# Six transformer layers on one core: modulation loads and units placed earlier, and matmuls of constants added at the ends of attentions

**Profiler page.** The page is one execution under the profiler, slowest core; times in us unless marked ns, Lnnn a source line. Parts: engine busy times, 40 slices in busy tenths (PEclk is TensorE's granted clock), DMA queues, the critical chain, the costliest instruction groups (busy, mean ns, idle before and its releaser), DMA issues.

```text
span 2205.4 us, 44603 instructions
## 1 busy us (share of the span) xinstructions
PE 2105.9 (95%) x17278; PEld 1998.8 (91%) x17278; DVE 1566.6 (71%) x2508; ACT 1155.0 (52%) x2157; POOL 0.2 (0%) x4
## 2 busy tenths in 40 slices
PE   7899999998999999999999999999998999999999
PEld 6788899987888999898999887999887999898999
DVE  6586688765857887666888666888776885666554
ACT  4455455544555555665455555555565554655443
POOL 0000000000000000000000000000000000000000
PEclk9999999999999999999999999999999999999999
DMA  5465499845544998643999534799634996642665
GB/s 150 122 165 155 144 306 313 263 116 132 154 144 150 318 311 259 173 128 92 291 315 308 153 116 134 232 314 312 170 88 144 306 314 202 170 124 88 196 193 153
DMA packets 546490, 436.50 MB, mean 198 GB/s; under 512 B 27680, under 2 KB 472264, under 8 KB 546248
## 3 DMA queue, kind: packets, MB, share of 16 engines
q1 hardware_dynamic: 545208, 433.16, 65.0%
q10 hardware_dynamic: 1168, 1.77, 0.3%
HBM read 433.82 MB, written 1.05 MB: 197 GB/s over the span
## 4 chain that ended last, share of the span: by engine, by line
PE 79%; DVE 10%; ACT 5%; DMA 3%; issue 1%; DVEq 1%; SPq 1%; ACTq 0%
PE bank L732 13%; PE bank L734 12%; PE bank L733 12%; PE acc L732 8%; PE acc L733 7%; PE acc L734 7%; PE bank L953 2%; DVE w_lo L1957 2%; ACT w_hi L1406 2%; PE bank L1275 1%; DVE head_work L1907 1%; PE bank L802 1%; PE bank L801 1%; PE bank L805 1%; PE bank L963 1%
## 5 line engine op out<-in xcount | busy, mean ns | idle before, releaser
L1406 ACT ACTIVATE w_hi<-wslot 128x1024 fp32r<-128x1024 f32 x606 | 630.0, 1056 | 479.8 <-PE acc L734 186.5
L732 PE MATMUL bank<-h_hi,w_hi 128*128 128x256 f32 x2784 | 785.0, 282 | 12.7 <-DVE w_lo L1957 4.9
L734 PE MATMUL bank<-h_hi,w_lo 128*128 128x256 f32 x2784 | 771.0, 277 | 0.0
L733 PE MATMUL bank<-h_lo,w_hi 128*128 128x256 f32 x2784 | 770.8, 277 | 0.0
L1957 DVE TENSOR_TENSOR w_lo<-wslot,w_hi 128x1024 fp32r<-128x1024 f32 x412 | 494.4, 1221 | 179.2 <-ACT w_hi L1406 178.3
L732 PEld LDWEIGHTS bank<-h_hi,w_hi 128*128 128x128 f32 x2784 | 523.9, 188 | 28.5 <-DVE w_lo L2047 10.2
L733 PEld LDWEIGHTS bank<-h_lo,w_hi 128*128 128x128 f32 x2784 | 524.2, 188 | 2.2 <-issue 1.7
L734 PEld LDWEIGHTS bank<-h_hi,w_lo 128*128 128x128 f32 x2784 | 524.0, 188 | 0.0
L732 PE MATMUL acc<-mid_hi,w_hi 128*128 128x256 f32 x1120 | 315.5, 282 | 7.3 <-DVE mid_lo L2499 4.1
L733 PE MATMUL acc<-mid_lo,w_hi 128*128 128x256 f32 x1120 | 309.8, 277 | 0.0
L734 PE MATMUL acc<-mid_hi,w_lo 128*128 128x256 f32 x1120 | 309.6, 276 | 0.0
(11 more groups left out here) (295 smaller groups left out, 3033.6 us busy)
## 6 DMA issues: line engine op xcount, KB each, us to landing
wslot<-in_ada_w_dram SPq DMA_DIRECT2D x192, 512.0 KB, 5.9
wslot<-in_ffn_w_gate_dram SPq DMA_DIRECT2D x88, 512.0 KB, 4.9
wslot<-in_ffn_w_up_dram SPq DMA_DIRECT2D x88, 512.0 KB, 5.5
wslot<-in_ffn_w_down_dram SPq DMA_DIRECT2D x88, 512.0 KB, 4.3
wslot<-in_w_in_dram SPq DMA_DIRECT2D x72, 512.0 KB, 5.3
wslot<-in_sb_w_in_dram SPq DMA_DIRECT2D x48, 512.0 KB, 4.8
wslot<-in_w_ffn_gate_dram SPq DMA_DIRECT2D x44, 512.0 KB, 5.0
wslot<-in_w_ffn_up_dram SPq DMA_DIRECT2D x44, 512.0 KB, 5.6
```

The costliest lines, as they stand in the source:

```text
L732: pe.matmul(dst, w_hi[:, w, cols], hi, start=start, stop=False, skip_group_check=True)
L733: pe.matmul(dst, w_hi[:, w, cols], lo, start=False, stop=False, skip_group_check=True)
L734: return pe.matmul(dst, w_lo[:, w, cols], hi, start=False, stop=stop, skip_group_check=True)
L1406: return act.activation(dst, src, ACT.Copy)
```

**Old kernel.**

| what | before |
|---|---|
| time, median of 3 runs (lowest, highest) | 2203.46 us (2201.32, 2204.95) |
| profiled execution: time, span | 2207.14 us, 2205.4 us |
| busy: PE, DVE, ACT | 2105.9 us (95%), 1566.6 us (71%), 1155.0 us (52%) |
| mean granted clock of TensorE | 0.991 |
| moved by DMA | 436.50 MB, mean 198 GB/s |
| longest wait at a stick-breaking attention's end (PE L870 for pt) | 1.9 us |

**Task.**

```python
c_act = jax.nn.silu(c)
for i in range(DEPTH_2):                     # 4 layers
    mod = c_act @ ada_w[i] + ada_b[i]        # ada_w[i]: 1024 x 6144
    sh1, sc1, g1, sh2, sc2, g2 = [m[:, None, :] for m in jnp.split(mod, 6, axis=-1)]
    h = modulate(rms_norm_2(x, norm_gain[i, 0]), sh1, sc1)
    ...                                      # y: attention of this layer
    x = x + g1 * y
    h = modulate(rms_norm_2(x, norm_gain[i, 1]), sh2, sc2)
    x = x + g2 * swiglu(h, ffn_w_gate[i], ffn_w_up[i], ffn_w_down[i])
```

**Change tried.** In a feed-forward block the four loads of the first modulation block are issued ahead of all other loads of the block's first two steps, and VectorE does the first two of its units before step 0, the other two in step 1; from then on every step holds two units (before, the units began in step 1, with four in step 2). In the attentions `keep_warm(b, n)` issues n matmuls of constant tables into a bank that nothing reads afterwards: eight at the end of each stick-breaking attention, nine at the end of the block-selecting and of the sliding-window attention, three in each differential attention, 40 in all.

```diff
-                    two_steps([None, 2 * P], [0, P], [base[n] + n % 2 + n // 4 for n in range(6)], *block(0), a_base)
+                    layer, first = block(0)
+                    if layer is not None:
+                        for n in range(ADA_SLOTS):
+                            ada_unit(layer, n, first, a_base[n])
+                    two_steps([None, 2 * P], [0, P], [base[n] + n % 2 + n // 4 for n in range(6)], None, None, None)
...
                     later_sums(j)
                     if more:
                         key(j + 1)
+                    else:
+                        keep_warm(1, 6)
                     values(m, b)
+                    if not more:
+                        keep_warm(1, 2)
...
                     if more:
                         turn(i + 1)
+                    elif i:
+                        keep_warm(0, 3)
...
                     else:
+                        if more:
+                            keep_warm(0, 2)
                         turn_weights(i)
+                        keep_warm(0, 1)
                         values(i)
                         if att == "da":
                             out_sums(i)
+                        if not more:
+                            keep_warm(0, 2)
                 out(n - 1, att != "da")
...
+                    if ada == 0:
+                        dve.wait_ge(cact_ready, 1)
+                    for n in range(2 if blocks else 0):
+                        ada_unit(at, ada, 0, n, False)
                     step(0, 0, first=True)
-                    step(1, 1, some((0, 0, False), (0, 1, False)))
-                    step(2, 0, some((0, 2, False), (0, 3, False), (1, 0, False), (1, 1, False)))
-                    step(3, 1, some((1, 2, False), (1, 3, True)))
-                    for lo, hi in runs([i < blocks for i in range(NF // 2 - 1)], 2):
+                    step(1, 1, some((0, 2, False), (0, 3, False)))
+                    for lo, hi in runs([i < blocks for i in range(NF // 2 - 1)], 1):
                         with dve.Fori(lo, hi) as i:
```

**Outcome.** Run time went down by 0.77%.

| what | before | after |
|---|---|---|
| time, median (lowest, highest; 5 runs each) | 2203.46 us (2199.51, 2208.12) | 2187.30 us (2185.69, 2191.10) |
| ratio of the times, 95% interval | | 0.9923 [0.9908, 0.9938] |
| profiled execution: time, span | 2207.14, 2205.4 us | 2185.69, 2183.9 us |
| mean granted clock of TensorE | 0.991 | 0.996 |

The kernel became faster by 16.2 us in the medians; the interval of the ratio is 14 to 20 us of 2203.46. The two profiled executions differ by 21.5 us, since the one of before was slower than its median and the one of after is the fastest of its five.

A forecast was written before the change was run, and what follows sets the result against it. TensorE was taken as the path, waiting only at feed-forward blocks' starts and attentions' ends. 2203.5 us less 9 (feed-forward) and 5 (attention ends) gave 2189.5 us; likeliest 2190, between 2181 and 2199 us.

The forecast's parts named there:

- issuing the loads into a nearly idle DMA: Feed-forward blocks with modulation: weights loaded earlier, when the DMA is nearly idle; counted within the 9 us gained there.
- The feed-forward term: Five blocks with modulation: TensorE's waits of 5.6 and 4.9 us behind step 2's four units go; 9 us gained.
- the expected 0.3 us of delay in each block: Two units ahead of step 0 take about 3.0 us on VectorE, which idles 2.82 us there; each block loses 0.3 us.
- The attention term: Attention ends: full clock would return up to 11.8 us; less costs and waits for VectorE, 5 us gained.
- Its costs: Attentions: most of the 40 added matmuls fall into waits; the rest cost about 4 us.
- The six matmuls ahead of the values: Stick-breaking attentions: six added matmuls exceed the wait of 1.9 us by some 0.6 us.
- The two matmuls ahead of the next-to-last transposes: First two attentions and the block-selecting one: two added matmuls meet no wait and cost 0.85 us each.
- The way to a slower kernel: Clock falls anyway, most of the 40 matmuls (17 us) on the path: 2211 us; slower by over 0.2% had chance 0.05.

The follow-up runs named there:

- the feed-forward part alone: Against the whole change, the six added calls of `keep_warm` taken out, earlier loads and units kept: 2193.92 us, ratio 0.9945 to the kernel before.

**Why the prediction was right.**

The forecast was 2190 us, from 9 us gained in the feed-forward blocks and 5 at the ends of attentions; measured were 2187.3 us, 0.77% less than before (0.62 to 0.92%).

**Main cause: four modulation units no longer stand in one step on VectorE.** A unit is VectorE's multiplication of one slot of `ada_w` rows by `c_act`. In the kernel before, step 2 of each feed-forward block with modulation held four of them, and TensorE waited behind them, first for the rows to transpose, then for split weights. With the loads and units moved and no matmuls of constants added, the kernel was 0.55% faster (12.1 us), and the five blocks were 13.5 us shorter together. With the units alone reordered, behind the old loads, the blocks were 13.9 us shorter; with the loads alone only 2.5 us. So it is the order on VectorE, and issuing the loads into a nearly idle DMA, which the forecast named beside it, adds nothing that the blocks show once the units are spread. The times of the whole kernel do not tell the two apart: 12.1 us faster (8.6 to 15.9) with units and loads moved, 10.2 (6.8 to 13.5) with the units alone. Spreading the units without putting two of them ahead of step 0 was not run.

**The feed-forward term was mis-sized, 9 us instead of 12 to 14.** It was the 10.5 us of the two waits less 0.3 us in each of five blocks. Two things were off. First, idle time is less than what a wait costs. Before the change, in the fourth block (timeline: start, duration, idle before):

```profile
1408.20 0.28 PE L734 MATMUL bank<-h_hi,w_lo 128*128 128x256 f32 x1
1409.33 0.65 PE L742 MATMUL bank<-const,ysq 128*128 128x128 f32 x4 [0.85 <-DVE ysq L1907]
...
1412.44 0.28 PE L734 MATMUL acc<-mid_hi,w_lo 128*128 128x256 f32 x1
1413.47 0.38 PE L732 MATMUL bank<-h_hi,w_hi 128*128 128x256 f32 x1 [0.75 <-DVE w_lo L1957]
```

Matmuls start every 0.115 us there, but are shown as 0.28 us long. From start to start the two waits are 1.13 and 1.03 us, 1.0 and 0.9 us more than a step without a wait, where the idle column has 0.85 and 0.75. Added up in this way over the five blocks (from 12 us after each block's norm on), start-to-start gaps above 0.3 us fell from 17.6 to 3.6 us, each counted less 0.12: 14.0 us, beside 14.8 us by which the five blocks became shorter in the profiled executions. The two waits make up 12.4 us of it. The other 1.6 us are waits for split products, which the forecast left out and which the change does not reach steadily: 4.8 us before, 3.2 after, 4.9 with units and loads moved and no matmuls added. Second, the expected 0.3 us of delay in each block reached nothing. After the change the first product starts a little later behind its activation, but the rounding after it does not (timeline of VectorE after the change, then ScalarE's):

```profile
1378.39 2.42 DVE L1922 SCALAR_TENSOR_TENSOR head_work<-wslot,c_act,head_work 128x512 f32<-128x512 f32 x3
1380.73 0.42 DVE L2511 TENSOR_TENSOR mid<-silu_g,bank 128x256 f32<-128x256 f32 x1
```

```profile
1380.15 0.38 ACT L1852 ACTIVATE silu_g<-bank 128x256 f32<-128x256 f32 x1 [2.89 <-PE bank L809]
1380.43 1.05 ACT L1421 ACTIVATE w_hi<-wslot 128x1024 fp32r<-128x1024 f32 x1
1381.38 0.41 ACT L1421 ACTIVATE mid_hi<-mid 128x256 fp32r<-128x256 f32 x1
```

The product starts 0.58 us after the activation (0.42 before), still well inside the 1.05 us in which ScalarE rounds a weight tile; the rounding of the product follows 1.23 us after the activation, as it did before (1388.83 to 1390.06 us). TensorE's wait for the first split product of a block is 0.27 to 0.28 us in all five, before and after.

**The attention term was right, 5 us, and so was its mechanism; that the size came out is in part luck.** Matmuls of constants were to keep the granted clock up at the attentions' ends, at some cost in time. The 40 matmuls alone made the kernel 0.18% faster (4.0 us, between 1.5 and 6.2), and the granted clock at the ends of the second stack's four attentions was 1.00 in both profiled kernels that have them. The mean granted clock rose from 0.990 to 0.995 (medians of 21 runs without and 11 with them alone). By estimate 0.005 of 2200 us is 11 us of work at full speed, so net of the costs less than half of what the clock gave back became time. At the end of the last stick-breaking attention before the change TensorE ran at the lower of its two levels, 1.2 GHz (the stretch from 2005 to 2011 us was granted 0.50):

```profile
2004.49 0.78 PE L870 MATMUL bank<-pt,v_sb 128*64 128x256 f32 x4 [1.89 <-DVE pt L1987]
...
2006.72 0.55 PE L732 MATMUL acc<-y_hi,w_hi 128*128 128x256 f32 x1 [1.02 <-DVE y_lo L1992]
2007.07 0.41 PE L733 MATMUL acc<-y_lo,w_hi 128*128 128x256 f32 x1
2007.28 0.41 PE L734 MATMUL acc<-y_hi,w_lo 128*128 128x256 f32 x1
```

and after it at 2.4 GHz (granted 1.00 from 1983 to 1990 us):

```profile
1982.83 2.75 PE L775 MATMUL bank<-const 128*128 128x256 f32 x12
1985.52 0.66 PE L874 MATMUL bank<-pt,v_sb 128*64 128x256 f32 x4
...
1986.33 1.13 PE L775 MATMUL bank<-const 128*128 128x256 f32 x4
...
1989.99 0.28 PE L736 MATMUL acc<-y_hi,w_hi 128*128 128x256 f32 x1
1990.11 0.28 PE L737 MATMUL acc<-y_lo,w_hi 128*128 128x256 f32 x1
1990.22 0.28 PE L738 MATMUL acc<-y_hi,w_lo 128*128 128x256 f32 x1
1990.34 2.97 PE L1290 MATMUL bank<-sqT,const 128*128 128x256 f32 x13
```

A matmul of the last output projection started every 0.21 us before and every 0.11 to 0.12 us after. The Trainium skill, page "TensorE: Matmul & The Clock Gate", section "Wait — 56ns, not 53.3ns?", has a matmul start every N / 1.2 GHz at the lower level and every N / 2.4 GHz plus 2.5 ns at the upper one, by estimate 0.213 and 0.109 us for 256 columns: the trace agrees with the first and lies a little above the second. From the values' start to the first matmul behind the output projection the time fell from 7.37 us (2004.49 to 2011.86) to 4.82 (1985.52 to 1990.34).

**Its costs: one was right, the other was paid only in part.** The six matmuls ahead of the values were to exceed the stick-breaking wait by 0.6 us; the values start 3.67 us after the second head's sums (1981.85 to 1985.52), 3.04 before, so 0.63. The two matmuls ahead of the next-to-last transposes of the differential and block-selecting attentions were to cost 0.85 us each, since those transposes meet no wait. They do come 0.86 us later, but in the two differential attentions what follows them waits for VectorE anyway. In the second layer, before and after:

```profile
526.74 1.02 PE L968 MATMUL bank<-head_work,const 128*128 128x512 f32 x2
527.60 0.49 PE L988 MATMUL bank<-const,pr 128*128 128x128 f32 x3
529.92 0.67 PE L999 MATMUL bank<-pt,v_sb 128*128 128x256 f32 x2 [1.83 <-DVE head_work L2069]
```

```profile
524.90 1.02 PE L976 MATMUL bank<-head_work,const 128*128 128x512 f32 x2
525.76 1.03 PE L775 MATMUL bank<-const 128*128 128x256 f32 x4
526.62 0.49 PE L996 MATMUL bank<-const,pr 128*128 128x128 f32 x3
...
528.08 0.67 PE L1007 MATMUL bank<-pt,v_sb 128*128 128x256 f32 x2 [0.54 <-DVE head_work L2084]
```

The values start 3.18 us after the rotation in both; their wait shrank from 1.83 to 0.54 us by what was put before it. In the first layer they start 3.22 us after it in both. The block-selecting attention's wait there was shorter, 0.99 us, and its values start 2.67 us after the rotation before and 3.22 us after the change: 0.55 us of the 0.85 were paid. The costs seen are thus 0.63 us twice and 0.55 once, 1.8 us where about 4 were expected. By estimate, 4.0 us gained and 1.8 us paid make some 6 us of clock that became time, where the forecast had reckoned with 9; the two errors nearly cancelled.

**The way to a slower kernel was not taken.** It had the clock fall all the same and most of the 40 matmuls, 17 us in all, lie on the path. At those four ends the clock stayed up, and most of the matmuls fell into waits. That the first two layers' attentions took 2.75 us more in the profiled execution is not shown to be a cost of theirs: without any matmuls added they took 4.11, 3.50 and 1.79 us more than in the execution of before in three other kernels, and with them alone 0.05 us more.

**What to carry to other kernels.**

Where an engine off the critical path has spare time on average, look at how its work stands in time: four optional units in one step stalled TensorE, two in each step did not, and moving them by a step gained more than moving their loads. Matmuls of constants pay at a chain of short waits when they fit into them and the work behind would run at half clock; count what they delay at the next wait behind them, not at the first instruction. Sum start-to-start gaps rather than idle times when sizing waits of a pipelined engine.

**What was not expected of the hardware.**

The place where TensorE's clock falls is not the same in each execution of the same waits: without the added matmuls, the stretch from 1020 to 1040 us was granted 0.91 in two profiled executions (before, and with the feed-forward part alone), 1.00 in a third (with the units alone) and 0.83 in a fourth (with the loads alone), though each ends its attention in the same 1.9 and 1.0 us of waiting. It also fell where no single wait was long: in the kernel before it was 1.00 from 1670 to 1673 us and 0.50 from 1674 to 1680 us, and TensorE had waited for 2.18 and 0.63 us with work between; a wait of 1.02 us came only in the half-speed stretch. And a wait of this engine costs some 0.17 us more than its idle time shows, since the last matmul before it is shown as 0.28 us long where the next one could have started after 0.115.
